# Matmuls into an unread bank in three waits of TensorE

### What is the reference?

```python
shift1, scale1, gate1, shift2, scale2, gate2 = split(silu(c) @ mod_w + mod_b)
h = rmsnorm(x, g_pre_mix) * (1.0 + scale1) + shift1
q, k, v, lx, lg = split(h @ w_in)
# rotary embedding of q and k, windowed attention over q, k, v
# conv and gated linear recurrence over lx, times gelu(lg)
x = x + gate1 * rmsnorm(concat(attn, lru) @ w_out, g_post_mix)
x = x + gate2 * rmsnorm(mlp(rmsnorm(x, g_pre_mlp) * (1.0 + scale2) + shift2), g_post_mlp)
```

### What does the change do?

A helper issues n matmuls of 128 x 512 from the lx weights and hT into bank 0, whose content nobody reads. It is called with 24 between the two halves of the shift, with 8 after the second half and ahead of the wait for VectorE's SHB, and with 3 after the bias row and ahead of the wait for ROWB. All else is unchanged.

```diff
+        def pe_spin(pe, n):
+
+            for _ in range(n):
+                pe.matmul(bank(0), lhsT=wlx[:, 0, 0:128], rhs=hT[:, 0, 0:512], start=True, stop=True)
+
...
-            for n in (0, 1):
-                pe_gemc(pe, n)
+            pe_gemc(pe, 0)
+            pe_spin(pe, 24)
+            pe_gemc(pe, 1)
+            pe_spin(pe, 8)
             pe.wait_ge(sh_ok, 3)
             pe_bias_cols(pe, wlx, 7, 16)
             pe.wait_ge(d_wkv, 16)
             pe_bias_row(pe, wkv, 6, 256)
+            pe_spin(pe, 3)
             pe.wait_ge(ones_ok, 1)
             pe.wait_ge(bias_ok, 2)
```

### What did one profiled run look like?

One profiled execution on the slowest core, in us unless ns is written; L12 is line 12 of the kernel. 1 busy time (PEld: TensorE's weight loads), 2 busy tenths in 40 slices (PEclk: granted clock), 3 DMA queues, 4 the chain that ended last, 5 costly groups with the idle time before them and its releaser, 6 DMA issues.

```text
span 460.2 us, 6874 instructions; the slowest of 8 cores (459.2 to 460.2 us)
## 1 busy us (share of the span) xinstructions
PE 390.0 (85%) x2365; PEld 196.1 (43%) x2403; DVE 223.7 (49%) x297; ACT 204.3 (44%) x343; POOL 93.5 (20%) x102
## 2 busy tenths in 40 slices
PE   0058699988985764998899999999999999999995
PEld 0057474433452331544546444444444444444442
DVE  0235187955888889778765434434430222112222
ACT  0964066768797988358654333333330111100111
POOL 1701056956634333300001000100000000000000
PEclk9997779999989757799999999999999999999999
DMA  7999999850199981968997938999502211222211
GB/s 218 245 169 164 169 172 186 211 93 1 33 152 190 239 167 30 155 229 156 285 161 130 152 79 127 158 170 172 106 2 91 93 46 52 87 93 91 90 48 46
DMA packets 13378, 60.51 MB, mean 131 GB/s; under 512 B 1792, under 2 KB 4512, under 8 KB 8736
## 3 DMA queue, kind: packets, MB, share of 16 engines
q0 software_dynamic: 5584, 35.59, 48.2%
q1 hardware_dynamic: 7760, 24.48, 15.4%
HBM read 86.20 MB, written 9.45 MB: 208 GB/s over the span
## 4 chain that ended last, share of the span: by engine, by line
PE 73%; DMA 11%; ACT 5%; issue 5%; DVE 4%; POOL 1%; DVEq 0%; ACTq 0%; SPq 0%; POOLq 0%
PE ps L609 24%; PE ps L626 24%; DMA RD<-mod_w_p 8%; PE ps L372 4%; PE ps L469 4%; PE ps L401 3%; DMA vecs_s<-vecs 2%; PE ps L433 2%; PE ps L517 2%; PE ps L452 2%; PE ps L328 2%; PE ps L437 1%; PE ps L420 1%; PE ps L481 1%; ACT RF L638 1%
## 5 line engine op out<-in xcount | busy, mean ns | idle before, releaser
L626 PE MATMUL ps<-XB,XA 128*128 128x512 bf16 x501 | 110.1, 379 | 0.6
L626 PEld LDWEIGHTS ps<-XB,XA 128*128 128x128 bf16 x512 | 50.1, 98 | 60.4
L1008 DVE TENSOR_TENSOR XA<-STG 128x512 bf16<-128x512 f32 x64 | 44.2, 692 | 64.5 <-ACT STG L775 64.5
L775 ACT ACTIVATE STG<-ps 128x512 f32<-128x512 f32 x64 | 38.0, 597 | 69.6 <-PE ps L609 68.8
L609 PE MATMUL ps<-RC,RD 128*128 128x512 bf16 x252 | 55.4, 379 | 0.2
L1018 DVE SCALAR_TENSOR_TENSOR STG<-ps,stat,RF 128x1024 f32<-128x1024 f32 x7 | 9.0, 1284 | 81.4 <-ACT stat L799 81.4
L795 ACT ACTIVATE STG<-ps 128x1024 bf16<-128x1024 f32 x7 | 7.2, 1023 | 85.9 <-PE ps L626 85.9
L609 PEld LDWEIGHTS ps<-RC,RD 128*128 128x128 bf16 x256 | 25.0, 98 | 30.2
L609 PE MATMUL ps<-RC,XA 128*128 128x512 bf16 x125 | 28.0, 379 | 1.9 <-DVE RC L914 1.7
L469 PE MATMUL ps<-XA,RD 128*128 128x512 bf16 x125 | 28.3, 379 | 0.2
L372 PE MATMUL ps<-RC,XA 128*128 128x512 bf16 x122 | 27.8, 379 | 0.8 <-ACT STG L656 0.4
(11 more groups left out here) (212 smaller groups left out, 605.4 us busy)
## 6 DMA issues: line engine op xcount, KB each, us to landing
XB<-w_down_p POOLq DMA_DIRECT2D x8, 1024.0 KB, 21.7
XA<-mod_w_p POOLq DMA_DIRECT2D x5, 1024.0 KB, 17.2
XB<-mod_w_p POOLq DMA_DIRECT2D x4, 1024.0 KB, 17.8
RD<-w_up_p POOLq DMA_DIRECT2D x4, 1024.0 KB, 18.2
STG<-x_scratch SPq DMA_DIRECT2D x8, 512.0 KB, 3.3
y<-STG SPq DMA_DIRECT2D x7, 512.0 KB, 2.6
RD<-mod_w_p POOLq DMA_DIRECT2D x3, 1024.0 KB, 32.4
STG<-x_p SPq DMA_DIRECT2D x1, 2048.0 KB, 10.3
```

The costliest lines, as they stand in the source:

```text
L626: ins = pe.matmul(PS[t % 4][:, hf * 512:(hf + 1) * 512], lhsT=actT[:, c, t * 128:(t + 1) * 128], rhs=wdn[:, c, hf * 512:(hf + 1) * 512], s ...
L775: act.activation(out=RL[n % 4], in_=bank(n % 4 if n < 12 else n % 8), func=AF.Relu).then_inc(f_relu, 1)
L1008: dve.tensor_tensor(out=actT[:, c, th * 512:th * 512 + 512], in0=rl, in1=rl, op=ALU.mult).then_inc(f_act, 1)
```

### How fast was the old version?

| | before |
|---|---|
| median of 3 runs | 462.06 us (461.37 to 473.24) |
| profiled execution, time | 461.78 us |
| profiled execution, span | 460.2 us |
| TensorE matmul busy | 390.0 us (85%) |
| VectorE busy | 223.7 us (49%) |
| ScalarE busy | 204.3 us (44%) |
| GpSimd busy | 93.5 us (20%) |
| granted TensorE clock, mean by core | 0.942 to 0.950 |

### What happened to the run time?

The kernel needs nearly the same time, 0.49% more.

The kernel with the 35 matmuls took 464.27 us in the median of 6 runs, against 461.97 us for the kernel before on the same chip. The ratio is 1.0049 with a 95% interval of 1.0038 to 1.0061: 2.3 us slower, clear of noise and well inside 2%.

A forecast was written before the change was run, and what follows sets the result against it. TensorE was taken to set the end of core 4 around the change. A 3.1 us later second half less 1.8 us of clock gain made 1.3 us later: 463.3 us, range 461.3 to 465.2 us.

The forecast's parts named there:

- The first 24 start the second half about 3.1 us later: Between the shift's halves: 24 matmuls take about 5.2 us in a 2.12 us wait, so the second half starts 3.1 us later.
- The groups of 8 and 3 add nothing: After the shift and bias row: 1.75 us and 0.65 us of matmuls, as long as the waits they fill, add about nothing.
- The clock comes back, for 2.3 us at most: Bias row and first key/value tile: 0.83 us regained each, part of that again for the second tile, 2.3 us at most.
- VectorE's convolutions let 1.1 to 2.3 us of it through, in the middle 1.8 us: Ahead of the rotary work: VectorE's slack of about 1.1 us limits the clock gain to 1.1 to 2.3 us, middle 1.8.
- What lies behind passes the delay on unchanged: Projections behind the key/value projection, all on TensorE: they pass on the 1.3 us delay, giving 463.3 us.
- The way to the other side: Attention stage: waiting for ScalarE and VectorE, it absorbs the late shift while the clock gain stays, 460.8 us; no chance of its own.

### Why was the prediction right in its direction and low in its sum?

The kernel is 2.3 us slower (461.97 to 464.27 us, ratio 1.0049, 1.0038 to 1.0061), where 463.3 us, 1.3 us slower, was forecast. The main cause is that the 24 matmuls are far longer than the wait they stand in. They take 5.2 us at full clock, TensorE's list is worked in order, and in the trace the second half of the shift starts when they end: 5.98 us after the first half on every core, where its weights had let it start after 3.3 us in the mean of 24 cores. With 8 in place of the 24 and all else the same, the kernel took 461.47 us against 462.32 us before (ratio 0.9974), so the same idea with a shorter filler makes the kernel faster, and the 16 extra matmuls are worth about 3.5 us. With 16 in place of the 24 the ratio was 0.9988. The traces explain 1.4 us of the 2.3 us; where the rest arises is open.

- *The first 24 start the second half about 3.1 us later.* Right, and a little high. On core 4 the distance from the first half to the second went from 3.06 to 5.98 us, 2.9 us; in the mean of the cores of all profiles it is 2.7 us longer.
- *The groups of 8 and 3 add nothing.* Right. From the second half to the bias columns it was 2.74 us before and 2.69 us after on core 4. It holds only while the clock is up: with the 24 taken out, the 8 ran mostly at 0.50 and that distance was 4.02 us in the mean. They bring little too: with the 24 alone the kernel took 464.92 us, ratio 1.0045.
- *The clock comes back, for 2.3 us at most.* The mechanism is right: on core 4 the granted clock was 0.50 from about 52 to 62 us before and 1.00 throughout after, and the bias row took 1.03 us instead of 1.87.
- *VectorE's convolutions let 1.1 to 2.3 us of it through, in the middle 1.8 us.* The cap is real, but this term was mis-sized. From the second half of the shift to the projections of lg, core 4, on which the prediction was read, went from 29.11 to 27.82 us: 1.3 us. That is nearly what VectorE could give: its convolutions start 0.35 us sooner, and its pause of 0.85 us behind them is gone. The 1.1 us of slack was read as all of VectorE's idle time from 66 to 72 us, of which this pause is 0.85 us; the middle of the range lay well over it, and TensorE now waits 1.31 us for the rotary work instead of 0.43 us. Over all cores the gain was 1.7 us against the first profile of the kernel before and 1.3 us against its three profiles, as the clock stays at 0.50 for a different time on each core and in each execution.
- *What lies behind passes the delay on unchanged.* The projections did: the stretch from the second half of the shift to the lg projections is 27.8 us on all cores. Behind them it held in the run with one-column fillers, which reached the lg projections 9.9 us late and the end 9.5 us late in the mean of the cores. For the change itself it is open, as the time rose by more than the traces show up to the lg projections. The attention stage took 96.9 us in the mean after, against 96.3 us before, with a granted clock between 0.81 and 0.87 that was lower where the stage was longer. But it took 96.8 us with 8 in the first group, 95.8 us with 16, and 96.1 us with the one-column fillers, so a later start doesn't make it longer by itself.
- *The way to the other side, a delay absorbed in the attention stage (460.8 us).* It didn't happen: the kernel was slower with the 24, and of a delay of 9.9 us nearly all reached the end.

The forecast of 1.3 us came close to the 1.4 us that the traces show up to the lg projections (2.7 - 1.3) partly by luck: both terms of its sum were too large, and their errors cancel. With the 0.6 us of the attention stage the profiles show 2.0 us in the mean span of the cores; the timed runs on one chip show 2.9 us in that mean and 2.2 us in the median time. So 0.8 to 1.5 us behind the lg projections have no cause that a run shows. Single executions scatter as much: the mean span of the cores went from 460.0 us, in the profiled one, to 461.5 us over the seven executions of the changed kernel on that chip. That the cores had been drawn together by the DMA wait, and now end further apart, was thought of and isn't so: the slowest lay 2.0 us over the mean before and 1.4 us after.

### What carries over to other kernels?

Matmuls that fill a wait to hold the clock should not be longer than the wait usually is, as they are worked to their end even when the data has landed. The wait here was 2.4 us in the mean of 24 cores (1.06 to 3.68 us). With 24 matmuls, 5.2 us long, the kernel lost 2.3 us; with 16, 3.5 us long, the ratio was 0.9988; with 8, 1.7 us long, which is over the shortest wait but under the mean, it gained 0.9 us. Read the waits of all cores before choosing the number, and price what they hold up by the part of the wait that they overrun, less what the clock gives back up to the next engine that becomes the limit. Size that gain by the pause of the next engine and not by the middle of a range: here the pause was 0.85 us where 1.8 us was counted on. A clock gain read from one execution is only as good as that execution: here the same kernel showed 28.1 to 30.0 us for the same stretch.

### What did the runs show of the hardware?

- TensorE's clock fell while the engine was never idle: with one-column matmuls from start to start in 25 ns, filling 1.00 of its time from 49 us on, it went to 0.50 just before 52.5 us. With 512-column matmuls in the same place it stayed at 1.00. The 25 ns are what the Trainium skill ("TensorE: Matmul & The Clock Gate", the part on the gap of 56 ns) names as the least distance between two matmuls; 32 of them took 0.80 us from start to start here, which agrees.
- A run of 200 one-column matmuls stopped after 140 for 3.14 us on core 0 and for 5.13 us on core 4, with nothing but issue named; 64 of them later stopped after 36, for 4.28 us on core 0. No run shows what it waited for.
- The attention stage of the changed kernel took from 95.1 us (granted clock 0.87 in 90 us of it) to 97.5 us (0.81) on the cores of one execution, while the 114.0 us of the up projections behind it were the same on all of them.
